# A rule for when the last loads of w_down may be issued, in a transformer layer on eight cores

### What is the reference?

```python
D_MODEL, SEQ, FFN_HIDDEN = 2048, 512, 5632

def swiglu(h, w_gate, w_up, w_down):
    return (jax.nn.silu(h @ w_gate) * (h @ w_up)) @ w_down

# in hybrid_layer, after adaLN, attention, short convolution and output projection:
h2 = rms_norm(x, g_ffn_pre) * (1 + sc2) + sh2
x = x + gt2 * rms_norm(swiglu(h2, w_gate, w_up, w_down), g_ffn_post)
```

### What was edited?

A load of the last seven 1 MB loads (`U_LAST` - 7 to `U_LAST` - 1) gets one more wait before it is issued: the load two places ahead of it must have landed. Each of the four 0.5 MB loads waits for the load three places ahead of it. The wait is on SyncE, in the loop that issues the loads, after the wait for the buffer. Sizes, buffers and order of the loads and the work of TensorE stay as they are.

```diff
+STEP_FROM = U_LAST - 7
+
+
+def lands_first(u):
+
+    return u - (2 if u < U_LAST else 3)
+
...
                         sp.wait_ge(h2_t, 2)
+                if kind == "w" and u >= STEP_FROM:
+                    landed = ("w", lands_first(u))
+                    sp.wait_ge(stage_in[SLOT[landed]], 16 * FILL[landed])
                 to = stage[s]
                 load = lambda dst, src: sp.dma_start(dst, src).then_inc(stage_in[s], 16)
```

### What does the profiler show before the change?

How to read it: one execution, slowest core, us unless ns; L and a number is a source line. 1 busy time by engine, 2 the same in 40 slices (tenths; PEclk the granted TensorE clock), 3 DMA queues, 4 the chain that set the end, 5 groups by cost and what they waited for, 6 DMA issues and landing times.

```text
span 900.0 us, 6221 instructions; the slowest of 8 cores (895.6 to 900.0 us)
## 1 busy us (share of the span) xinstructions
PE 659.6 (73%) x2683; PEld 244.3 (27%) x2683; DVE 217.9 (24%) x231; ACT 102.2 (11%) x161; POOL 31.3 (3%) x36
## 2 busy tenths in 40 slices
PE   1566569999999637888795966867756777676665
PEld 0132114434445102234242322223211223121111
DVE  0111004557877757244132100000000002000001
ACT  1632007000000111231021000001000001000000
POOL 4000001000700000000000000000000000000000
PEclk9868768999998758999898998899999999989999
DMA  9999999999999999999999999999999999999995
GB/s 285 320 334 334 330 335 333 339 327 338 341 335 327 339 341 323 332 338 337 333 332 335 342 347 338 341 338 338 342 340 339 340 338 339 339 344 325 327 332 170
DMA packets 35132, 297.14 MB, mean 330 GB/s; under 512 B 3940, under 2 KB 4632, under 8 KB 10016
## 3 DMA queue, kind: packets, MB, share of 16 engines
q1 hardware_dynamic: 34128, 296.27, 98.0%
q10 hardware_dynamic: 496, 0.43, 0.2%
q0 software_dynamic: 480, 0.05, 0.1%
HBM read 296.20 MB, written 0.52 MB: 330 GB/s over the span
## 4 chain that ended last, share of the span: by engine, by line
DMA 81%; PE 12%; DVE 4%; SPq 1%; ACT 1%; issue 1%; DVEq 0%; ACTq 0%
DMA stage<-in_w_ada 20%; DMA broad<-in_w_up 16%; DMA wide<-in_w_ada 12%; DMA broad<-in_w_gate 8%; DMA stage<-in_w_in 7%; DMA stage<-in_w_down 6%; DMA broad<-in_w_down 6%; DMA broad<-in_w_out 5%; PE PS L1465 5%; PE PS L1151 3%; DVE acc L879 2%; PE PS L1173 1%; DVE acc_first L879 1%; PE PS L1287 1%; PE PS L1264 1%
## 5 line engine op out<-in xcount | busy, mean ns | idle before, releaser
L1465 PE MATMUL PS<-broad,h 128*64 128x512 f32 x704 | 187.4, 646 | 69.1 <-DMA broad<-in_w_up 39.5
L1226 PE MATMUL PS<-stage,xT 128*128 128x512 f32 x320 | 146.7, 620 | 1.7 <-ACT rawB L630 1.7
L1465 PEld LDWEIGHTS PS<-broad,h 128*64 128x64 f32 x704 | 60.5, 145 | 193.1 <-issue 92.1
L1226 PEld LDWEIGHTS PS<-stage,xT 128*128 128x128 f32 x320 | 62.8, 198 | 83.4 <-issue 79.6
L879 DVE SCALAR_TENSOR_TENSOR acc<-stage,sil,acc 128x2048 f32<-128x2048 f32 x30 | 70.9, 2362 | 37.1 <-DMA stage<-in_w_ada 36.9
L1173 PE MATMUL PS<-wide,silp 128*32 128x512 f32 x256 | 50.4, 928 | 39.2 <-DMA wide<-in_w_ada 38.3
L1110 DVE COPY both<-PS 128x512 f32<-128x512 f32 (+1 forms) x6 | 3.8, 682 | 258.7 <-PE PS L1465 258.7
L1151 PE MATMUL PS<-broad,hid 128*64 128x512 f32 x192 | 48.7, 654 | 23.0 <-DMA broad<-in_w_down 21.6
L1151 PE MATMUL PS<-stage,hid 128*64 128x512 f32 x144 | 34.8, 604 | 19.5 <-DMA stage<-in_w_down 19.5
L1264 PE MATMUL PS<-stage,own 128*32 128x512 f32 (+1 forms) x256 | 33.2, 638 | 11.0 <-DMA stage<-in_w_in 11.0
L879 DVE SCALAR_TENSOR_TENSOR acc_first<-stage,sil,acc_first 128x2048 f32<-128x2048 f32 x15 | 37.9, 2530 | 9.5 <-DMA stage<-in_w_ada 9.3
(11 more groups left out here) (198 smaller groups left out, 366.6 us busy)
## 6 DMA issues: line engine op xcount, KB each, us to landing
stage<-in_w_ada SPq DMA_DIRECT2D x64, 1024.0 KB, 20.5
wide<-in_w_ada SPq DMA_DIRECT2D x16, 2048.0 KB, 31.2
stage<-in_w_in SPq DMA_DIRECT2D x32, 1024.0 KB, 27.0
broad<-in_w_gate SPq DMA_DIRECT2D x16, 2048.0 KB, 34.2
broad<-in_w_up SPq DMA_DIRECT2D x16, 2048.0 KB, 37.2
broad<-in_w_down SPq DMA_DIRECT2D x12, 2048.0 KB, 31.6
stage<-in_w_down SPq DMA_DIRECT2D x18, 1024.0 KB, 13.8
broad<-in_w_out SPq DMA_DIRECT2D x8, 2048.0 KB, 25.7
```

Of the source, the lines that this page charges most:

```text
L1226: last = mm(PS[:, bank, :], xT[:, k, P * t:P * t + P], columns(k), start=(k == 0), stop=(k == KC - 1))
L1465: last = mm(PS[half_rows(q % 2), q // 2, :], h2[:, k, :], w[:, c:c + BANK], start=(k == 0), stop=(k == KC - 1))
```

### How fast was the old version?

| What | Value |
|---|---|
| Time, median of 2 runs | 901.91 us (901.72 to 902.09) |
| The profiled execution, its own time | 901.76 us |
| Its span from the first to the last instruction, slowest core (core 5) | 900.0 us |
| Spans of the eight cores | 895.6 to 900.0 us |
| TensorE busy with matmuls, share of the span | 73% |
| VectorE, ScalarE busy | 24%, 11% |
| Moved by DMA | 297.14 MB, 330 GB/s over the span |
| Share of DMA in the chain that ended last | 81% |

### Did it help?

The edit cost 0.55% of the run time.

| | Before | After |
|---|---|---|
| Time, median | 902.02 us (10 runs) | 907.05 us (11 runs) |
| Ratio after to before | | 1.0055, 95% interval 1.0042 to 1.0067 |
| Span of the profiled execution, slowest core | 900.0 us (core 5) | 904.9 us (core 3) |
| Spans of the eight cores | 895.6 to 900.0 us | 897.8 to 904.9 us |
| From the landing of the ninth last 1 MB load to the last landing, mean of 8 cores | 29.9 us | 34.2 us |

The change is slower by 5.0 us, 0.55%. The ninth last 1 MB load is where the rule begins to act: the first load that it holds back, the seventh last, waits for it. A landing is read as the start of the first weight load of TensorE that had waited for the data; in both profiles TensorE waits for nearly every load here. "Idle" is worked out from windows of 1 us: one minus the DMA share, summed over the stretch, so 2.7 us is as if all 16 engines had rested for 2.7 us.

A forecast was written before the change was run, and what follows sets the result against it. The prediction took the arrival of w_down to bound the kernel where the change acts. A gain of 0.5 to 1 us and idle gaps of about as much summed to about zero: 901.7 us, range 899.2 to 904.5 us.

The forecast's parts named there:

- What bounds the end: Where the change acts: arrival of w_down bounds, about 3.05 us for each 1 MB load; what follows the last landing doesn't change.
- Do two loads under way starve the engines?: At the gated loads: no on average, as some 2.2 us fixed stand against 3.05 us of running load, margin 0.85 us.
- fixed part of 2.2 us: In each load's time: estimated from a 128 KB store landing in 2.6 us, about 0.4 us of it its own data.
- the lone engine at the end: From 888 us, DMA share 0.08 then 0.05: one engine alone, which sets the last landing at 891.1 us.
- What the evening out brings: At the last landing: less spread between the 16 DMA engines wins a fraction of 3 us, 0.5 to 1 us.
- What the gaps take back: While the first gated loads wait: idle gaps of the engines take back about as much as the 0.5 to 1 us gain.
- The strongest way to the other side: At the eleven gated loads: the late engine changes, each adds 0.3 to 0.5 us, time 906 us; no separate chance given.

### Why was the prediction wrong?

The prediction said 901.7 us, no change, with 899.2 to 904.5 us; the time was 907.05 us. The main cause of the 5 us: when the first held-back load (the seventh last of 1 MB) is issued, only one 1 MB load (3.05 us of transfer) is still queued, and most of the 16 DMA engines have already finished their part of it (13 of 16 on the slowest core). They stand idle, 2.7 us in all, where the kernel before shows 0.05 us. With that one wait alone, and the ten others left out, the same 2.65 us of idle time stood there, and the stretch from the ninth last 1 MB load to the last load took 32.3 us, against 29.9 us before and 34.2 us with the whole change. The rest comes from the loads held to two under way after it.

- **What bounds the end.** The prediction said that the arrival of w_down does, at 3.05 us for each 1 MB load, and that the tail behind it stays. Right: after the change too the chain is made of landings alone, and the tail behind the last landing is 9.0 us, against 8.9 before.
- **Do two loads under way starve the engines?** Here the prediction failed. It set a fixed part of 2.2 us against the 3.05 us of the load still running, and found 0.85 us to spare "on average". But the wait ends with the latest engine. The early ones lead it by about 3 us, a number that the prediction read itself from the lone engine at the end, and used only for the gain. The condition is 2.2 + 3 against the transfer still queued. For one 1 MB load it fails by 2.15 us (an estimate; 2.7 us were idle). The 3 us were also too little for that place: at the landing that ends the first wait, the middle one of the 16 engines was done 3.9 us before the last (this head start is read from the times at which the engines incremented the load's semaphore; mean of 8 cores), and with that the condition fails by 3.05 us. Over 24 cores of three traces, the idle time was 2.1 to 4.4 us where the head start was 3.0 us or more, and 0.35 and 0.7 us on the two cores where it was 0.9 and 1.3 us. Two 1 MB loads, 6.1 us, are just enough on average: with each load waiting for the third ahead the idle time fell to 0.75 us and the ratio to 1.0014 (0.9989 to 1.0039). With the rule of two on 2 MB loads, six cores of eight had no hole, and the two with one were those with the largest head starts (5.4 and 5.6 us).
- **What the evening out brings.** "A fraction of the 3 us, 0.5 to 1 us." The effect is real: idle time in the last 6 us fell from 3.2 to 1.4 us, and the lone engine's three microseconds to about one. It comes from the first hole, in which the late engine catches up: the head start falls from 3.9 us to 0.6 us within two loads. No kernel tried here turned it into time. Even three under way, with 2.0 us idle in the last 6, wasn't faster than the kernel before.
- **What the gaps take back.** "About as much", 0.5 to 1 us. This is the mis-sized term. Between the ninth last 1 MB load and the last load the gaps cost 4.3 us net. About 2.4 of them were there with the first wait alone (32.3 less 29.9); the other 1.9 came with the ten waits behind it. This split compares traces that needn't be of one chip. On another chip, the kernel whose added waits hold nothing back took 30.3 us for this stretch, so chips differ here by some 0.4 us. Two traces of one chip give nearly the same for the first wait: from the ninth last to the last 1 MB load, 26.2 us with that wait alone and 24.3 us with no 1 MB load held, 1.9 us.
- **The strongest way to the other side** was that each of the eleven gated loads adds part of a gap, 0.3 to 0.5 us, for 906 us. It came nearest to the time. It had the lasting part (0.26 us a load on one chip and 0.3 to 0.4 on another, by landings), but not that about half of the loss falls at once at the first load.

The Trainium skill gives a DMA a fixed cost of about 2.0 us, most of it for the write receipt behind the last byte ("DMA: Bandwidth & Descriptors", "Anatomy of one DMA — SWDGE (gpsimd) path"; these loads are issued from SyncE, not by that path). Here it was about 2 us from the issue at 862.08 us to the rise of the DMA share after 864 us. The size is the same, but the place isn't: this stretch lies ahead of the load's bytes, and not behind the last one.

What stays open: how large the lasting cost of a gated load is. Eleven more gated loads cost 0.16 us each by the time and 0.26 us each by the landings, on one chip, and the intervals are wide. Nor is it settled what it consists of: behind the first hole the DMA share was 0.97 in the trace of the change (0.98 before) with fewer bytes moved at that share, but 0.93 in the repeated change on another chip (0.99 there with waits that hold nothing back). Whether a rule with three under way gives a real but small loss, of up to 0.4%, or none, isn't settled either.

### What carries over to other kernels?

A semaphore of a load speaks for the slowest of the DMA engines, so a load issued on a landing needs enough transfer queued behind that landing to cover two things: the time until its own bytes move, and the lead of the early engines. Here that was 5.2 us (1.7 MB) with the lead read off the lone engine at the end, and 6.1 us (2 MB) with the head start at the landing that the first held-back load waits for. With one 1 MB load queued the change cost 5 us; with two of them, or with one of 2 MB, 1.3 and 1.4 us were measured, which is hardly clear of noise. The full hole comes once, since it takes away the head start that made it (3.9 us before it, 0.6 us behind it). A ragged finish of the engines (one alone for 3 us) looks like time to be won, but in this kernel throttling the queue ahead of it, the only way that was tried, paid more for an even finish than it gave back.

### What wasn't expected of the hardware

- The engines don't always move the same amount while they are busy. In the stretch from 6 us behind the ninth last landing to 6 us ahead of the last, GB/s divided by the DMA share is 310 after and 329 before, means of 8 cores. It can't be put down to the change: the same changed kernel on another chip gives 329, and the kernel there whose waits hold nothing back 330. What lowered it in that one trace is open.
- A load that waited for a landing took 6 to 8 us from issue to landing with two under way, while 2.2 us and its own 3.05 us make only 5.3. The rest is most likely the load ahead, which the same engines still have to move.
- The clock of TensorE halved for a few microseconds behind the hole on several cores, and the matmuls of a load then took about 3.4 us (868.69 to 872.04) in place of 1.9. On the slowest core after:

```profile
870.00:872.00 2.00, 2.00 (x6) 0.24 (x2) 0.00 (x0) 0.00 (x0) 0.00 (x0) 0.50 0.83 250
```

The granted clock is 0.50 there (1.2 of 2.4 GHz). TensorE was back at waiting for data a load later (1.99 us of wait ahead of 876.08 us), so it cost nothing at the end. That it comes from the idle stretch isn't shown: lone windows at 0.50 stand in other stages of both profiles.
